# Absorbed query products and the value weights' split moved from the start of the fourth stage to the end of the third

## The chip, the cores and the metric

The kernel runs on all 8 cores of one Trainium2 chip. Every core runs the same program on its own share of the queries and holds all keys itself; no core waits for another. The metric is the device time in microseconds (us) of the slowest core. Engines are named as in the profile: PE is the matmul engine (PEld its weight loads), DVE the vector engine, ACT the scalar engine, POOL GpSimd, SP the engine that issues the DMAs.

## The reference

One layer of a streaming encoder with three groups of heads over 2048 frames and 16 meta tokens, 1024 wide:

```python
def hybrid_layer(x, ...):
    h = rmsnorm(x, g_norm)
    proj = h @ w_in                       # split into q_a, ckv, q_i, ... of the three groups
    y_a = dsa_mixer(q_a, rmsnorm(ckv), ...)   # top-256 keys by an indexer, latent keys and values
    y_b = swa_sink_mixer(q_b, k_b, v_b, ...)  # a band of 128 keys, a sink for each head
    y_c = stick_breaking_mixer(q_c, k_c, v_c) # all earlier keys, products instead of softmax
    return x + concat(y_a * silu(g_a), y_b * silu(g_b), y_c * silu(g_c)) @ w_out

def dsa_mixer(...):
    q_abs = einsum('bthd,rhd->bthr', q, w_uk)      # the absorbed queries: 8 heads, 128 latents
    logits = einsum(q_abs, c_sel) * D_HEAD ** -0.5 - slope * dist
    o_lat  = einsum(softmax(logits), c_sel)
    return einsum('bqhr,rhd->bqhd', o_lat, w_uv)   # values out of the latents
```

The change touches the two small products of `dsa_mixer`: `q_abs` (queries times `w_uk`) and the values (latents times `w_uv`, which this kernel computes ahead, for all keys). Float32 operands of large products are split into a high part in the format fp32r and a low part, value minus high part, and multiplied in three passes.

## The kernel before, in words

A core owns two blocks of 128 queries (g = 0 and 1). The program has five stages. `project_tokens` makes the latents and the core's own projections, `keys_and_choice` the keys of group C and the choice of 256 keys, `stick_breaking` (the **third stage**) mixes group C, `softmax_mixers` (the **fourth**) mixes groups B ("band" steps) and A ("lat" steps), and `project_out` multiplies by `w_out` and normalises. Each engine's program is written out by hand in order; waits on semaphores tie them. The second and third stages share one block of code. Between the third and the fourth, and between the fourth and the fifth, the blocks end: every engine waits until all engines have come to the end, then all start.

PSUM has 8 banks of 512 float32. In the third stage scores fill banks 0 and 1 or 2 and 3 in turn, transposes banks 4 and 5, and the mixed outputs banks 6 and 7.

**End of the third stage.** Its last step, s = S + LAG - 1 = 17, works on head 7 of g = 0: PE waits for DVE's scan of that head (L1685 and L1688), transposes its rows in three groups (L1588), ACT copies each out of PSUM (L1652), and PE multiplies them with the values (L1601). Beside this runs the gate of group C: ACT takes a sigmoid (L1628), POOL multiplies (L1551), ACT writes a high part (L1657), DVE the low part (L1705), and DVE's `gated` (L1699) joins gate and mixed output of g = 0, last of all. SP has issued the loads of the fourth stage by then (L1539, `mixer_loads`); its own last instruction waits until they are in, which the semaphore `next_in` counts.

**Start of the fourth stage.** PE works on `units`, each with a slot of two banks, 0 and 1 or 2 and 3 in turn:
- two "q" units: 4 products each of `wuk` with `q_raw` (L1972). ACT copies them to the high part of `qa` (L2094), DVE subtracts for the low part (L2181).
- "v" units: latents times `wuv_hi` and `wuv_lo` (L1979), 3 products in the first and 6 in each other one; ACT copies them to their places (L2099).
- "band" units: 8 products (L1987), which DVE takes with L2199, 4 times. One "band" step follows every two "v" units in four steps; then come the "lat" steps (L1995).

`wait_slot` keeps a unit back until the unit two before it has been taken, so the first "v" unit waits for the low part of the first "q" unit. The split of `wuv` is made at the start of this stage: ACT writes `wuv_hi` (L2139), POOL subtracts for `wuv_lo` (L1945). ACT then loads the table of the exponential (L2141), runs a warming activation, and writes the high part of group C (L2143), all before it comes to the first "q" unit. DVE makes the masked distances of g = 0 (L2174), a low part (L2254), the two low parts of `qa`, and then the distances of g = 1 (L2174, 2064 columns).

## Time and profile before

| what | us |
|---|---|
| three runs: median (lowest to highest) | 687.64 (685.67 to 690.89) |
| the profiled execution | 687.83 |
| its span on the slowest core, core 3 | 686.1 |
| spans of the other seven cores | 674.4 to 683.0 |

The profiled execution's own time is 1.7 us above its longest span: what lies around the first and the last instruction. The engines of core 3 were busy for 622.0 us (PE, 91% of the span), 422.9 us (DVE), 342.9 us (ACT) and 106.5 us (POOL). A granted clock of 1.00 is TensorE's upper level, 2.4 GHz, and 0.50 the lower, 1.2 GHz; the mean over the span was 0.983 to 0.990 on the eight cores.

### The profile page before, as it was taken

How to read it: one execution, taken by the hardware profiler on the slowest of the kernel's cores; microseconds unless marked ns; L12 is line 12 of the kernel's file. 1: busy time of each engine (PE TensorE's matmuls, PEld its weight loads, DVE VectorE, ACT ScalarE, POOL GpSimd, SP SyncE). 2: the span in 40 equal slices, each digit the busy share in tenths (PEclk: the TensorE clock that was granted, in tenths of full speed). 3: DMA queues.
4: the chain of work that ended last, by engine and by line, in shares of the span. 5: the costliest groups of instructions: out<-in, count | busy, mean ns of one | idle time of the engine just before them, and what ended most of it. 6: DMA issues, size and time to landing. Idle time of an engine off the chain costs nothing. (4 is left out here: it accounts for less than half of the span.)

```text
span 686.1 us, 11612 instructions; the slowest of 8 cores (674.4 to 686.1 us)
## 1 busy us (share of the span) xinstructions
PE 622.0 (91%) x4427; PEld 555.9 (81%) x4427; DVE 422.9 (62%) x710; ACT 342.9 (50%) x658; POOL 106.5 (16%) x95
## 2 busy tenths in 40 slices
PE   2868999997898999999999999899978989999895
PEld 1868999997787899998788888787757979887784
DVE  4662575547745746799999966666764435443344
ACT  4452665646655634144453134575656647556142
POOL 0222131210002110112005222220041510000000
PEclk9999999999999999999999999999999999999899
DMA  8878876633325261223203869799600200000081
GB/s 207 252 233 226 263 204 204 202 102 109 121 78 164 65 166 51 81 99 105 76 1 95 199 159 188 165 259 266 161 1 31 94 32 2 2 1 1 11 298 62
DMA packets 80839, 86.31 MB, mean 126 GB/s; under 512 B 9120, under 2 KB 70112, under 8 KB 79632
## 3 DMA queue, kind: packets, MB, share of 16 engines
q1 hardware_dynamic: 78368, 78.65, 41.2%
q0 software_dynamic: 2416, 6.91, 3.2%
q8 instruction: 36, 0.59, 0.4%
q14 instruction: 19, 0.16, 0.1%
HBM read 61.99 MB, written 18.30 MB: 117 GB/s over the span
## 5 line engine op out<-in xcount | busy, mean ns | idle before, releaser
L134 PE MATMUL first_ps<-h_hi,key_weights 128*128 128x416 f32 (+1 forms) x320 | 86.1, 350 | 2.4 <-PEq L274 1.9
L1077 PE MATMUL first_ps<-key_weights,h_hi 128*128 128x512 f32 (+1 forms) x272 | 85.2, 394 | 0.2 <-DVE m_stage L1305 0.2
L507 PE MATMUL first_ps<-h_hi 128*128 128x256 f32 (+1 forms) x240 | 72.0, 300 | 8.1 <-DVE p_stage L730 5.6
L507 PE MATMUL first_ps<-h_lo,h_hi 128*128 128x256 f32 (+1 forms) x240 | 70.2, 292 | 0.0
L507 PE MATMUL first_ps<-h_hi,h_lo 128*128 128x256 f32 (+1 forms) x240 | 69.7, 291 | 0.0
L134 PEld LDWEIGHTS first_ps<-h_hi,key_weights 128*128 128x128 f32 x320 | 58.7, 188 | 3.1 <-issue 2.9
L1077 PEld LDWEIGHTS first_ps<-key_weights,h_hi 128*128 128x128 f32 (+1 forms) x272 | 49.4, 182 | 13.4 <-issue 0.7
L1258 DVE TENSOR_SCALAR_CACHE_REDUCE plain_ki<-plain_first_keys,m_small 128x2064 f16<-128x2064 f32 x24 | 56.5, 2355 | 0.0
L1685 DVE TENSOR_TENSOR_SCAN m_rem<-m_rem,key_raw 128x1024 f32<-128x1024 f32 x16 | 36.6, 2287 | 31.7 <-ACT m_rem L1638 31.7
L134 PE MATMUL first_ps<-h_lo,key_weights 128*128 128x416 f32 (+1 forms) x160 | 55.9, 349 | 0.0
L507 PEld LDWEIGHTS first_ps<-h_hi 128*128 128x128 f32 x240 | 47.4, 197 | 8.9 <-issue 6.0
L1192 ACT ACTIVATE plain_qi<-m_row,m_small 128x1040 uint8<-128x1040 f32 x24 | 27.9, 1163 | 52.2 <-DVE m_small L1249 43.9
L1077 PE MATMUL first_ps<-key_weights,h_lo 128*128 128x512 f32 (+1 forms) x136 | 53.5, 393 | 0.0
L507 PEld LDWEIGHTS first_ps<-h_hi,h_lo 128*128 128x128 f32 x240 | 47.5, 198 | 0.0
L507 PEld LDWEIGHTS first_ps<-h_lo,h_hi 128*128 128x128 f32 x240 | 47.0, 196 | 0.0
L1995 PE MATMUL mixed_ps<-h_lo,a_qa 128*128 128x344 f32 (+1 forms) x240 | 43.5, 320 | 0.1
L2133 ACT ACTIVATE a_pT<-mixed_ps 128x512 f32<-128x512 f32 (+1 forms) x56 | 31.1, 595 | 24.9 <-PE mixed_ps L2030 17.0
L526 PE MATMUL first_ps<-p_lat_hi,h_hi 128*128 128x192 f32 (+1 forms) x136 | 37.5, 276 | 1.6 <-ACT p_latr L632 1.6
L1187 ACT ACTIVATE first_ps<-first_ps 128x688 f32<-128x688 f32 (+1 forms) x40 | 26.9, 672 | 24.1 <-PE first_ps L1167 23.4
L1995 PEld LDWEIGHTS mixed_ps<-h_lo,a_qa 128*128 128x128 f32 x240 | 34.8, 188 | 4.0 <-issue 1.9
L1125 POOL TENSOR_TENSOR key_weights<-key_raw,key_weights 128x1024 fp32r<-128x1024 f32 x6 | 14.5, 2424 | 145.9 <-ACT key_weights L1183 145.9
L526 PE MATMUL first_ps<-p_lat_hi,h_lo 128*128 128x192 f32 (+1 forms) x136 | 37.2, 273 | 0.0
(267 smaller groups left out, 1419.9 us busy)
## 6 DMA issues: line engine op xcount, KB each, us to landing
p_xt<-in_x SPq DMA_DIRECT2D x16, 512.0 KB, 6.1
plain_h_hi<-in_w_own SPq DMA_DIRECT2D x15, 512.0 KB, 7.3
plain_h_lo<-in_w_own SPq DMA_DIRECT2D x15, 512.0 KB, 6.8
s_k_c<-m_stage SPq DMA_DIRECT2D x32, 208.0 KB, 2.2
h_hi<-s_k_c SPq DMA_DIRECT2D x8, 516.0 KB, 15.1
key_raw<-in_w_key SPq DMA_DIRECT2D x8, 512.0 KB, 4.1
plain_h_lo<-in_w_out SPq DMA_DIRECT2D x8, 512.0 KB, 9.5
plain_h_lo<-plain_h_lo SPq DMA_DIRECT2D x16, 224.0 KB, 2.7
```

What stands on the lines that cost most here:

```text
L134: ins = nc.tensor.matmul(bank[:, 0:c1 - c0], w, h, start=k == 0 and j == 0, stop=k == KT - 1 and j == 2, skip_group_check=True)
L507: ins = nc.tensor.matmul(out, w, h, start=k == 0 and j == 0, stop=k == KT - 1 and j == 2)
L526: ins = nc.tensor.matmul(latent_bank(j), h, w, start=d == 0 and i == 0, stop=d == KT - 1 and i == 2)
L1077: ins = nc.tensor.matmul(out, h, w, start=k == 0 and j == 0, stop=k == KT - 1 and j == 2, skip_group_check=True)
L1125: nc.gpsimd.tensor_tensor(key_weights[:, n % 4, 1], w_raw[:], key_weights[:, n % 4, 0].bitcast(F32), ALU.subtract).then_inc(w_lo_done, 1)
L1187: nc.scalar.activation(slot(n), slot(n), ACT.Relu).then_inc(act_unit, 1)
L1192: nc.scalar.activation(junk, row(0), ACT.Sign, scale=-1.0, bias=mids[:, 0, k:k + 1], accum_out=up[:, 0, k:k + 1]).then_inc(counted, 1)
L1258: chain(nc.vector.tensor_scalar(order, row(1), mids[:, 1, k:k + 1], None, ALU.is_ge, ALU.add, accum_out=up[:, 1, k:k + 1]))
L1685: nc.vector.tensor_tensor_scan(upper[:, ::-1], upper[:, ::-1], hidden[:, ::-1], 1.0, ALU.mult, ALU.max).then_inc(upper_done, 1)
L1995: ins = nc.tensor.matmul(scores_of(u)[:, half, :], qa[:, x, h, q], ca[:, c, a:b], start=j == 0, stop=j == 2)
L2133: nc.scalar.activation(turned(b)[0:n, 0:w], ps[0:n, 4 + b % T_BANKS, 0:w], ACT.Copy).then_inc(act_T, 1)
```

## The change

The two "q" units leave the fourth stage's list. The same 8 products are issued at the end of the third: four ahead of the transposes of the last step, after a wait for the last scores to be taken and for all of `next_in`, into banks 0 and 1; four behind the last value products, into banks 4 and 5. `wuv_hi` is made by ACT at step s = S = 16 of the third stage, `wuv_lo` by DVE (before: POOL) at the same step of its own list. In the fourth stage ACT copies both "q" banks first of all, ahead of the table load; DVE subtracts both low parts ahead of the distances of g = 0, and makes the distances of g = 1 behind the scores of the first step. The slots are swapped, so that the first "v" unit goes to banks 2 and 3 and waits for nothing, and the second, in banks 0 and 1, for the first low part of `qa`. One PSUM tensor of 8 banks serves all stages, where there were two of the same size, one after the other.

```diff
+Q_UNITS = 2
+
+
+def query_bank(ps, i):
+
+    return ps[:, 4 * i:4 * i + 2, :].rearrange("p a b -> p (a b)")
...
+    loads = mixer_loads(t, scr, later)
+    next_loads = sum(dst is not None for _, dst, _ in loads) - 1
...
+        def next_queries(i):
+
+            if i == 0:
+                pe.wait_ge(act_unit, len(units))
+                pe.wait_ge(next_in, 16 * next_loads)
+            else:
+                pe.wait_ge(act_T, len(tr.groups))
+            for m in range(4):
+                h = 4 * i + m
+                nc.tensor.matmul(query_bank(ps, i)[:, MINE * m:MINE * m + MINE], later["wuk"][:, h, :], later["q_raw"][:, h // 2, :],
+                                 start=True, stop=True)
...
         for s in range(S + LAG):
+            if s == S + LAG - 1:
+                next_queries(0)
...
             values(n)
+        next_queries(1)
...
                 high_part(closing[s - LAG - 2])
+            if s == S:
+                act.wait_ge(next_in, 16 * next_loads)
+                nc.scalar.activation(later["wuv_hi"], later["wuv"], ACT.Copy).then_inc(wuv_hi_done, 1)
...
                 gated(closing[s - LAG - 1])
+            if s == S:
+                dve.wait_ge(wuv_hi_done, 1)
+                nc.vector.tensor_tensor(later["wuv_lo"], later["wuv"], later["wuv_hi"].bitcast(F32), ALU.subtract)
...
-    Q_UNITS = 2
-
-    units = [("q", i, None, None) for i in range(Q_UNITS)]
+
+    units = []
...
+        def first_bank(u):
+
+            return 2 * ((u + 1) % SLOTS)
+
         def slot(u):
-            return ps[:, 2 * (u % SLOTS):2 * (u % SLOTS) + 2, :].rearrange("p a b -> p (a b)")
+            return ps[:, first_bank(u):first_bank(u) + 2, :].rearrange("p a b -> p (a b)")
 
         def scores_of(u):
 
             _, _, c0, c1 = units[u]
-            return ps[:, 2 * (u % SLOTS):2 * (u % SLOTS) + 2, 0:(c1 - c0) // 2]
+            return ps[:, first_bank(u):first_bank(u) + 2, 0:(c1 - c0) // 2]
...
             nc.gpsimd.memset(pT_meta[:], 0.0).then_inc(pT_zeroed, 1)
-            pool.wait_ge(wuv_hi_done, 1)
-            nc.gpsimd.tensor_tensor(wuv_lo, wuv, wuv_hi.bitcast(F32), ALU.subtract).then_inc(wuv_lo_done, 1)
...
-                if kind == "q":
-                    for i in range(4):
-                        h = 4 * s + i
-                        ins = nc.tensor.matmul(slot(u)[:, MINE * i:MINE * i + MINE], wuk[:, h, :], q_raw[:, h // 2, :],
-                                               start=True, stop=True)
-                elif kind == "v":
-                    pe.wait_ge(wuv_lo_done, 1)
+                elif first_bank(u) == 0:
+                    pe.wait_ge(qa_lo_done, 1)
...
                     wait_read(b - T_BANKS)
+                else:
+                    pe.wait_ge(qa_lo_done, Q_UNITS)
...
-            nc.scalar.activation(wuv_hi, wuv, ACT.Copy).then_inc(wuv_hi_done, 1)
+            for i in range(Q_UNITS):
+                high_queries(i)
...
+            for i in range(Q_UNITS):
+                low_queries(i)
             distances(0)
 
             dve.wait_ge(stick_hi_done, 1)
             nc.vector.tensor_tensor(y_mixed["c"][:, 1, 0, :], plain["y_c"][:, 1, 0, :], y_mixed["c"][:, 0, 0, :].bitcast(F32), ALU.subtract).then_inc(stick_lo_done, 1)
-            for u in range(Q_UNITS):
-                low_queries(u)
-            distances(1)
             for s in range(S + LAG + 2):
                 if s < S:
                     scores(s)
+                if s == 0:
+                    distances(1)
                 if s - LAG - 3 in closing:
                     low_part(closing[s - LAG - 3])
                 if s - LAG - 1 in closing:
...
-        with nc.psum_tensor("first_ps", [P, 8, BANK], F32) as ps:
+        ps = ctx.enter_context(nc.psum_tensor("ps", [P, 8, BANK], F32))
+        with ExitStack():
```

PE, from the last value products of the seventh head of g = 0 to the start of the fourth stage. `m_rem` are the scanned rows, `m_pT` their transposes, `plain_h_hi` here holds `wuk` and `q_raw`. Before:

```order
L1588 MATMUL first_ps<-eye,m_rem 128x128 x8
L1588 MATMUL first_ps<-eye,m_rem 16x128
L1601 MATMUL first_ps<-m_pT,plain_h_lo 64x128 x16
L1601 MATMUL first_ps<-m_pT_meta,key_raw 64x128 x2
L2467 UNCONDITIONAL_BRANCH
L1963 UNCONDITIONAL_BRANCH
L1972 MATMUL mixed_ps<-plain_h_hi 128x256 x8
L1979 MATMUL mixed_ps<-h_hi,h_lo 128x512 x9
```

After:

```order
L1623 MATMUL ps<-plain_h_hi 128x256 x4
L1597 MATMUL ps<-eye,m_rem 128x128 x8
L1597 MATMUL ps<-eye,m_rem 16x128
L1610 MATMUL ps<-m_pT,plain_h_lo 64x128 x16
L1610 MATMUL ps<-m_pT_meta,key_raw 64x128 x2
L1623 MATMUL ps<-plain_h_hi 128x256 x4
L2495 UNCONDITIONAL_BRANCH
L1991 UNCONDITIONAL_BRANCH
L2003 MATMUL ps<-h_hi,h_lo 128x512 x9
```

The eight products of 256 columns stood behind the block's end and now stand in front of it, half of them ahead of the last eight transposes, which wait for DVE's scan.

ACT, the same stretch. L1628 (after: L1652) is the last gate sigmoid, L1652 (after: L1676) the copies of the transposes. Before:

```order
L1628 ACTIVATE plain_first_keys<-plain_h_hi 128x1024
L1652 ACTIVATE m_pT<-first_ps 128x512 x2
L1652 ACTIVATE m_pT_meta<-first_ps 16x128
L1657 ACTIVATE first_keys<-plain_first_keys 128x512
L2467 UNCONDITIONAL_BRANCH
L2087 UNCONDITIONAL_BRANCH
L2139 ACTIVATE h_hi<-plain_h_hi 128x512
L2141 ACT_TABLE_LOAD
L2141 ACTIVATE a_warm<-eye 128x1
L2143 ACTIVATE first_keys<-plain_first_keys 128x512
L2094 ACTIVATE a_qa<-mixed_ps 128x1024 x2
L2099 ACTIVATE key_raw<-mixed_ps 16x512
```

After:

```order
L1652 ACTIVATE plain_first_keys<-plain_h_hi 128x1024
L1698 ACTIVATE h_hi<-plain_h_hi 128x512
L1676 ACTIVATE m_pT<-ps 128x512 x2
L1676 ACTIVATE m_pT_meta<-ps 16x128
L1681 ACTIVATE first_keys<-plain_first_keys 128x512
L2495 UNCONDITIONAL_BRANCH
L2113 UNCONDITIONAL_BRANCH
L2126 ACTIVATE a_qa<-ps 128x1024 x2
L2168 ACT_TABLE_LOAD
L2168 ACTIVATE a_warm<-eye 128x1
L2170 ACTIVATE first_keys<-plain_first_keys 128x512
L2121 ACTIVATE key_raw<-ps 16x512
```

The copy that makes `wuv_hi` moved to between the last gate sigmoid and the last copies of transposes, and the two copies of `qa` moved to the head of the fourth stage.

DVE, from the third stage's `gated` of g = 1 to its first look at a band unit (L2199, after: L2225). Before:

```order
L1699 SCALAR_TENSOR_TENSOR plain_first_keys<-first_ps,c_v_last,m_gate 128x128 x4
L1705 TENSOR_TENSOR first_keys<-plain_first_keys,first_keys 128x512
L1699 SCALAR_TENSOR_TENSOR plain_first_keys<-first_ps,c_v_last,m_gate 128x128 x4
L2467 UNCONDITIONAL_BRANCH
L2156 UNCONDITIONAL_BRANCH
L2166 MEMSET a_ones 128x64
L2167 TENSOR_SCALAR a_nsink<-plain_h_hi 128x8
L2174 SCALAR_TENSOR_TENSOR plain_h_hi<-plain_h_lo 128x1040
L2254 TENSOR_TENSOR first_keys<-plain_first_keys,first_keys 128x512
L2181 TENSOR_TENSOR a_qa<-mixed_ps,a_qa 128x1024 x2
L2174 SCALAR_TENSOR_TENSOR plain_h_lo<-plain_h_lo 128x2064
L2199 ISA plain_h_hi,a_top<-mixed_ps,plain_h_hi 128x208
```

After:

```order
L1726 SCALAR_TENSOR_TENSOR plain_first_keys<-ps,c_v_last,m_gate 128x128 x4
L1743 TENSOR_TENSOR h_hi<-plain_h_hi,h_hi 128x512
L1732 TENSOR_TENSOR first_keys<-plain_first_keys,first_keys 128x512
L1726 SCALAR_TENSOR_TENSOR plain_first_keys<-ps,c_v_last,m_gate 128x128 x4
L2495 UNCONDITIONAL_BRANCH
L2183 UNCONDITIONAL_BRANCH
L2193 MEMSET a_ones 128x64
L2194 TENSOR_SCALAR a_nsink<-plain_h_hi 128x8
L2207 TENSOR_TENSOR a_qa<-ps,a_qa 128x1024 x2
L2201 SCALAR_TENSOR_TENSOR plain_h_hi<-plain_h_lo 128x1040
L2282 TENSOR_TENSOR first_keys<-plain_first_keys,first_keys 128x512
L2225 ISA plain_h_hi,a_top<-ps,plain_h_hi 128x208
```

DVE gets the subtraction that POOL did (L1743), between `gated` of g = 1 and the low part of group C; in the fourth stage the low parts of `qa` now stand first and only the shorter distances are left ahead of the band unit.

## Rows read from the trace of the kernel before

**Rows 1.** Cores: span, mean granted TensorE clock.

```profile
core 3: 686.1 us, clock 0.983
...
core 6: 683.0 us, clock 0.988
```

**Rows 2.** Windows of core 3: PE, PEld, DVE, ACT, POOL busy, granted clock, DMA.

```profile
504.00:505.00 1.00, 1.00 (x14) 1.00 (x12) 0.00 (x0) 0.23 (x1) 0.68 (x1) 0.50 0.00 0
516.94:640.00 123.06, 116.36 (x1041) 103.31 (x1043) 51.06 (x168) 74.42 (x157) 16.95 (x10) 0.97 0.07 23
```

**Rows 3.** Timeline of core 3, end of the third stage: start, duration, instructions, [idle before].

```profile
498.27 2.82 POOL L1551 TENSOR_TENSOR plain_h_hi<-plain_h_hi,plain_first_keys 128x1024 f32<-128x1024 f32 x1 [43.67 <-ACT plain_first_keys L1628]
...
498.99 2.16 DVE L1688 TENSOR_TENSOR_SCAN m_rem<-m_rem,c_zero 128x16 f32<-128x16 f32 x1
...
501.19 1.06 ACT L1628 ACTIVATE plain_first_keys<-plain_h_hi 128x1024 f32<-128x1024 f32 x1 [1.17 <-POOL plain_h_hi L1551]
...
501.29 1.06 PE L1588 MATMUL first_ps<-eye,m_rem 128*128 128x128 f32 x8 [1.70 <-DVE m_rem L1688]
502.15 1.07 ACT L1652 ACTIVATE m_pT<-first_ps 128x512 f32<-128x512 f32 x2
502.32 2.35 POOL L1551 TENSOR_TENSOR plain_h_hi<-plain_h_hi,plain_first_keys 128x1024 f32<-128x1024 f32 x1 [1.23 <-ACT plain_first_keys L1628]
...
502.99 3.59 PE L1601 MATMUL first_ps<-m_pT,plain_h_lo 128*64 128x128 f32 x32
...
505.43 0.69 DVE L1705 TENSOR_TENSOR first_keys<-plain_first_keys,first_keys 128x512 fp32r<-128x512 f32 x1 [3.27 <-ACT first_keys L1657]
...
506.41 0.39 PE L1601 MATMUL first_ps<-m_pT_meta,key_raw 128*64 128x128 f32 x4
506.85 1.13 DVE L1699 SCALAR_TENSOR_TENSOR plain_first_keys<-first_ps,c_v_last,m_gate 128x128 f32<-128x128 f32 x4 [0.72 <-PE first_ps L1601]
```

**Rows 4.** Timeline of core 3, start of the fourth stage.

```profile
508.27 0.63 ACT L2139 ACTIVATE h_hi<-plain_h_hi 128x512 fp32r<-128x512 f32 x1 [2.87 <-PEq L2467]
508.30 3.69 PE L1972 MATMUL mixed_ps<-plain_h_hi 128*128 128x256 f32 x16 [1.50 <-PEq L2467]
...
508.69 1.24 DVE L2174 SCALAR_TENSOR_TENSOR plain_h_hi<-plain_h_lo 128x1040 f32<-128x1040 bf16 x1
508.92 1.28 ACT L2141 ACT_TABLE_LOAD   x1
...
510.32 0.61 ACT L2143 ACTIVATE first_keys<-plain_first_keys 128x512 fp32r<-128x512 f32 x1
510.84 1.00 ACT L2094 ACTIVATE a_qa<-mixed_ps 128x1024 fp32r<-128x1024 f32 x1
...
511.88 2.42 DVE L2181 TENSOR_TENSOR a_qa<-mixed_ps,a_qa 128x1024 fp32r<-128x1024 f32 x2 [0.22 <-ACT a_qa L2094]
...
515.87 1.04 PE L1987 MATMUL mixed_ps<-h_hi 128*128 128x208 f32 x8
516.06 1.09 ACT L2099 ACTIVATE plain_h_lo<-mixed_ps 128x512 f32<-128x512 f32 x2 [1.32 <-PE mixed_ps L1979]
...
517.20 3.05 PE L1979 MATMUL mixed_ps<-h_hi,h_lo 128*128 128x512 f32 x12 [0.30 <-ACT plain_h_lo L2099]
...
521.21 0.37 DVE L2199 CUSTOM_DVE_ANT_0 plain_h_hi<-mixed_ps,plain_h_hi 128x208 f32<-128x208 f32 x1 [2.42 <-PE mixed_ps L1987]
```

**Rows 5.** Timeline of core 6, PE at the same two places.

```profile
502.36 1.97 PE L1601 MATMUL first_ps<-m_pT,plain_h_lo 128*64 128x128 f32 x32
...
506.86 3.69 PE L1972 MATMUL mixed_ps<-plain_h_hi 128*128 128x256 f32 x16 [2.32 <-PEq L2467]
```

**Rows 6.** Timeline of core 3, SP's queue: the last load of the fourth stage.

```profile
492.43 0.53 SPq L1539 DMA_DIRECT2D plain_h_hi<-in_sinks  x1
```

**Rows 7.** DMA of core 3, 470 to 520 us: KB each, us from issue to landing.

```profile
h_hi<-s_q_b SPq DMA_DIRECT2D x2, 512.0 KB, 12.1
...
plain_h_hi<-in_sinks SPq DMA_DIRECT2D x1, 4.0 KB, 5.6
```

46 lines of the change are left out of this document (20 added, 26 removed).

## The prediction, made blind

> **What bounds the kernel now.** I read the cores first: core 3 sets the time with a span of 686.1 us, core 6 is next with 683.0 [rows 1]; the profiled execution's own time is 687.83, 1.7 above the span. Then the windows: from the first band unit to 640 us PE is busy 116.36 of 123.06 us, DVE 51.06 and ACT 74.42 [rows 2]. So behind the seam of the third and fourth stages PE is the bound, with little slack, and work that starts earlier there ends earlier. The fifth stage starts when the fourth ends and does a fixed amount of work. What the change is worth is therefore read at one point: when PE starts the twelve value products of 517.20 [rows 4], the first work that the change does not reorder. I take that row as the finish line and read the timeline of the seam engine by engine up to it.
>
> In the third stage's last step PE sits idle for 1.70 us, from 499.59 to 501.29, until DVE's last scan ends [rows 3]. Its value products start at 502.99 and the last ends at 506.41 + 0.39 = 506.80. DVE's `gated` ends last, at 506.85 + 1.13 = 507.98, and PE's first product of the next stage starts at 508.30: 0.32 us for the end of the block. In the fourth stage the start of the row at 517.20 lies 8.90 us behind that. In those 8.90 us ACT is what the others wait for: `wuv_hi`, the table, the warming, group C's high part, and only at 510.84 the first copy of `qa`, though PE had made the bank earlier [rows 4].
>
> **The end of the third stage.** *First four products.* PE's 16 records of 128x256 (two for each of 8 products) take 3.69 us [rows 4], so four products take 1.85. They start at 499.59 in the idle stretch and end at 501.44; the transposes, which started at 501.29, start 0.15 later. Nearly all of the 1.85 is hidden by the wait for the scan; without that cover it would cost 1.85.
>
> They now wait for all of `next_in`, and the transposes, copies and values of the last head queue behind. The last load was issued at 492.43 [rows 6] and landed 5.6 us later [rows 7], at 498.0: 1.6 us ahead of PE. I take nothing for it. ACT has the same wait ahead of `wuv_hi` at 502.2, later still.
>
> *`wuv_hi`.* ACT ends the gate sigmoid at 501.19 + 1.06 and its copies start at 502.15 [rows 3], overlapping by 0.1. The new activation, 0.63 us long [rows 4], goes in front of them and delays them by 0.63 less that overlap, 0.55. PE's transposes are then done at 501.44 + 1.06 = 502.50, ahead of ACT, so ACT's delay alone counts: values start at 503.55.
>
> *The values' speed.* On core 3 the 32 value products took 3.59 us; on core 6 the same 32 took 1.97 [rows 3, 5]. On core 3 the granted clock was 0.50 beside them [rows 2], and the fall came behind the idle 1.70 us. That idle stretch is now filled with products, so I take 1.97 for core 3: values end at 503.55 + 1.97 + 0.2 = 505.75 (0.2 is what lay between the two rows' ends, 506.58 and 506.80). The Trainium skill ("TensorE: Matmul & The Clock Gate", What's actually happening) says that "the default state is throttled, and activity releases the throttle"; by that rule, the trace agrees.
>
> *Last four products.* Another 1.85 behind the values: PE ends at 507.60.
>
> *`wuv_lo` on DVE.* 0.69 us by the row of the same size, L1705 [rows 3], with 3.27 us idle in front of that row. It could hold back POOL's last gate multiply, or be held by it. The trace shows such a hold: a scan of 16 columns took 2.16 us and ended at 501.15, just behind POOL's multiply, which ended at 501.09 [rows 3]. POOL's next multiply starts at 502.32 and `wuv_hi` is done only at about 502.8, so POOL is first, DVE is held until 504.67 and done at 505.36, still ahead of L1705 at 505.43. Cost 0; were DVE first, POOL would be 0.69 late and so would DVE's chain.
> The Trainium skill has this as a rule ("SBUF — State Buffer", Who interferes with whom): a DVE instruction with two SBUF inputs and a GpSimd one that reads SBUF exclude each other, and the second to issue waits for the first. It speaks against moving the subtraction from POOL to DVE beside a multiply of POOL. By it the sum changes by 0 in the order above and by at most the 0.35 worked out next in the other; I keep 0.
>
> *Which ends last.* DVE: L1705 ends at 506.12, then `gated` of 1.13: 507.25, since the values are there by 505.75. PE ends at 507.60 and so ends the block (with DVE 0.69 late it would be 507.94, 0.35 more). With 0.32 for the end of the block PE restarts at 507.92, 0.4 earlier than 508.30. On core 6, whose values were fast already, the values end 0.55 later than before: 504.54 + 0.55 + 1.85 + 0.32 gives 507.26 against 506.86 [rows 5] (504.54 is the end of its last value product, worked out as 502.36 + 1.97 + 0.2): 0.4 later. So this part is worth -0.4 on core 3 and costs +0.4 on the others.
>
> No row shows how a block ends behind PE. The lower bound is 0 (PE restarts at once), the upper twice DVE's 0.32, should the emptying of PE's pipeline come on top; I take 0.32, the nearest row, and keep -0.3 to +0.3 for the range.
>
> **The start of the fourth stage.** Times now count from ACT's start (508.27 before). ACT: two copies of `qa` of 1.00 [rows 4], 2.0; table load and warming, from 508.92 to 510.32, 1.40: 3.40; group C's high part, from 510.32 to 510.84, 0.52: 3.92; the first v copy, half of a pair's 1.09, 0.55: 4.47; the second v unit's pair, 1.09, less an overlap of 0.1: 5.5. Before, that last copy ended at 517.15 - 508.27 = 8.88.
>
> PE keeps up: the first v unit runs at 0; the second waits for the first low part of `qa`, 1.0 + 2.42/2 = 2.2, and takes 6 x 0.25 = 1.5 by the row of 12 in 3.05: 3.7, ahead of ACT's 4.4. The band unit starts at 4.5 and takes 1.04: 5.55, and the twelve value products follow at 5.55 instead of 8.90: **-3.35**. ACT and PE come within 0.1 of each other here, so neither has more to give. The bounds: if PE had to wait for nothing but ACT's second copy, 5.5; if ACT's items did not overlap at all, 5.9: -3.0 to -3.4.
>
> DVE: low parts until 3.45, distances of g = 0 (1.24) until 4.7, group C's low part, 0.69, until 5.4, and the band unit is there at 5.55: just in time. The distances of g = 1, moved behind the first scores, take 1.24 x 2064/1040 = 2.5; DVE was idle for 2.42 at that place [rows 4]. They make the second band scores 0 to 0.3 late, and what comes next on PE waited for ACT, so 0. SP's load of a `w_out` tile waits for them; its product is wanted only in the last stages. POOL is left with nothing to do there, at no gain: nobody waited for it longer than for `qa`.
>
> One PSUM tensor in place of two at the same banks: 0. The 8 products, the copies and subtractions are the same in number.
>
> **The sum.** Core 3: -0.4 - 3.35 = -3.75, so 687.83 - 3.75 = 684.1. By core 6's terms +0.4 - 3.35 = -2.95, which from the median of 687.64 (0.19 under the profiled execution) gives 684.7. Core 3 keeps its lead over core 6 (3.1 us, of which this takes 0.8), but in other executions the slowest core need not be one with a low clock there, so I take -3.35 from the median: **684.3 us**.
>
> **The rivals.**
> 1. *The low clock comes back in the thinner restart.* PE now has idle stretches of about 1.3 us behind the first v unit and 0.8 behind the second, and 1.04 us of work between the latter and the block's end. For: on core 3 a clock of 0.50 followed an idle stretch of 1.70 us [rows 2, 3]; against: the two long idle stretches, 1.70 and the block's end (1.50; 2.32 on core 6 [rows 5]), are gone, and core 6 had both and no fall in its products. Price: 3.59 - 1.97 = 1.6, so 685.9.
> 2. *More low clock is saved.* PE idles again ahead of the next value products, behind 521 us, and at the end of the fourth stage, and the clock can fall there too. Earlier work meets such a fall at another place, or not at all: one fall less is another 1.6, so 682.7. Nothing in the rows says which way this goes, so its chance is small.
> 3. *The gain of the restart is given back.* If the block's end behind PE's products costs 1 us more, or DVE's tight chain holds the band unit by as much: -2: 685.7. It decides if a scan or a gate ends later than PE on DVE.
> 4. *Slower: PE waits for the loads.* The four products at 499.59 wait for every load, with the last head queued behind. 512 KB loads of the same queue took 12.1 us to land where the last took 5.6 [rows 7]. Landing 12.1 us behind 492.43 is 504.5: PE loses 4.9 us, the gain of 3.35 is gone, and the kernel is at 689.2. It decides against the change from a landing 1.6 + 3.4 = 5.0 us later than the one shown. Against it: the last loads are small and the queue was empty then.
> 5. *The change does nothing to the end*, if a wait of PE in the fourth stage sits on something that started before the seam. Against: after the finish line all inputs are on the core.
>
> **How the numbers follow.** Forecast 0.62 (683.0 to 685.8); rival 1 0.15; rival 2 0.08; rival 3 0.08; rival 4 0.04; rival 5 0.03. The three runs before lay from 685.67 to 690.89, and the median after will carry about a microsecond of that. The range takes in rivals 1, 2 and 3 with it: 681.8 to 687.4. A change of 1% is 6.9 us, about what a measurement of this kernel can tell from no change; the terms reach it on no side alone. Faster by over 1% needs two more falls of the clock saved and luck in the runs, 0.06; slower by over 1% needs rival 4 at its worst, 0.03; within 1%, 0.91.
>
> **What would show it.** Right: four products between 499 and 501.5 (by core 3's clock) and a wait of the last transposes that is nearly gone; clock 1.00 beside the last values; the block's end set by PE; ACT's first activation of the fourth stage a copy of `qa`; 5.5 us from restart to the twelve value products. Wrong: an idle stretch of PE on a load ahead of the four products; a granted clock of 0.50 between the v units and the band unit; more than 6 us from restart to the twelve products; a restart later than the one before by more than 0.6.

## The result, and the profile after

| | runs | median, us | lowest to highest |
|---|---|---|---|
| before | 14 | 687.58 | 685.25 to 701.44 |
| changed | 14 | 682.58 | 680.0 to 723.01 |

The ratio is 0.992, with a 95% interval of 0.9901 to 0.9939: 4.2 to 6.8 us of 687.6, about 5 us by the medians; a few disturbed runs, such as those that took over 700 us, are not in the ratio. Forecast were 684.3 us, 3.3 less than before, and a range of 681.8 to 687.4. So the time lies in the range, but 1.7 us below the forecast, and the forecast's 3.3 us lies outside the measured interval. The profiled execution took 684.64 us. Five of its cores, each with its span and mean granted clock:

```profile
core 0: 678.1 us, clock 0.988
core 1: 668.9 us, clock 0.989
core 2: 672.1 us, clock 0.993
core 3: 675.9 us, clock 0.989
...
core 5: 682.9 us, clock 0.988
```

Core 3 led before by 3.1 us [rows 1]; now it is core 5. So one core cannot be set against the same core. I mark four points on every core instead: the start of DVE's last 1024-column scan in the third stage (**scan**), the first DVE instruction of the fourth stage (**restart**), the first record of the twelve value products (**twelve**, the prediction's finish line), and the first activation of the fifth stage (**fifth**). The **seam** is what lies from scan to twelve. A **fall** is a stretch of a few microseconds in which the granted clock is 0.50.

**An undisturbed core.** The timeline of core 1 after, over the end of the third stage; columns are start, duration, engine, line and tiles, and in brackets the idle time before and who ended it. It answers to [rows 3] and [rows 5]:

```profile
488.08 2.29 DVE L1712 TENSOR_TENSOR_SCAN m_rem<-m_rem,key_raw 128x1024 f32<-128x1024 f32 x1 [2.81 <-ACT m_rem L1662]
488.37 1.06 ACT L1652 ACTIVATE plain_first_keys<-plain_h_hi 128x1024 f32<-128x1024 f32 x1 [0.17 <-DMA plain_h_hi<-s_gate]
...
490.85 1.89 PE L1623 MATMUL ps<-plain_h_hi 128*128 128x256 f32 x8
...
492.72 1.06 PE L1597 MATMUL ps<-eye,m_rem 128*128 128x128 f32 x8
493.58 0.61 ACT L1698 ACTIVATE h_hi<-plain_h_hi 128x512 fp32r<-128x512 f32 x1
493.76 2.37 POOL L1560 TENSOR_TENSOR plain_h_hi<-plain_h_hi,plain_first_keys 128x1024 f32<-128x1024 f32 x1 [1.23 <-ACT plain_first_keys L1652]
494.10 1.06 ACT L1676 ACTIVATE m_pT<-ps 128x512 f32<-128x512 f32 x2
494.23 2.44 DVE L1743 TENSOR_TENSOR h_hi<-plain_h_hi,h_hi 128x512 fp32r<-128x512 f32 x1 [0.63 <-ACT h_hi L1698]
494.73 0.09 PEld L1597 LDWEIGHTS ps<-eye,m_rem 128*16 128x16 f32 x1 [1.18 <-ACT m_pT L1676]
...
494.94 1.97 PE L1610 MATMUL ps<-m_pT,plain_h_lo 128*64 128x128 f32 x32
```

The four products took 1.89 us, forecast 1.85, and fill the idle 1.70 of [rows 3] and more: the transposes show no wait at all. `wuv_hi` stands between the gate sigmoid and the copies. `wuv_lo` (L1743) was held: 2.44 us where the row of the same size in [rows 3] has 0.69, and it ends at 496.67, 0.54 behind POOL's multiply (493.76 + 2.37 = 496.13); the prediction had this hold and its cost of 0. The Trainium skill ("SBUF — State Buffer", Who interferes with whom) calls the port pair that DVE and GpSimd share "an exclusive lock"; by that rule, the trace agrees. DVE's next work (L1732) starts at 496.88 and had waited 0.21 for ACT, so the hold cost nothing.

The same core at the start of the fourth stage. It answers to [rows 4]:

```profile
499.33 1.94 ACT L2126 ACTIVATE a_qa<-ps 128x1024 fp32r<-128x1024 f32 x2 [2.48 <-PEq L2495]
499.35 0.93 PE L2003 MATMUL ps<-h_hi,h_lo 128*128 128x512 f32 x3 [0.30 <-PEq L2495]
...
500.45 2.36 DVE L2207 TENSOR_TENSOR a_qa<-ps,a_qa 128x1024 fp32r<-128x1024 f32 x2 [0.75 <-ACT a_qa L2126]
501.28 1.28 ACT L2168 ACT_TABLE_LOAD   x1
501.74 1.66 PE L2003 MATMUL ps<-h_hi,h_lo 128*128 128x512 f32 x6 [1.45 <-DVE a_qa L2207]
...
503.83 1.15 PE L2011 MATMUL ps<-h_hi 128*128 128x208 f32 x8 [0.43 <-ACT key_raw L2121]
...
504.81 3.18 PE L2003 MATMUL ps<-h_hi,h_lo 128*128 128x512 f32 x12
...
506.79 2.30 DVE L2201 SCALAR_TENSOR_TENSOR plain_h_lo<-plain_h_lo 128x2064 f32<-128x2064 bf16 x1
...
510.48 3.05 PE L2003 MATMUL ps<-h_hi,h_lo 128*128 128x512 f32 x12 [1.61 <-ACT plain_h_lo L2121]
```

ACT copies `qa` first; PE ends the block and waits 0.30 for it (forecast 0.32); the twelve value products follow 504.81 - 499.35 = 5.46 behind PE's first product (forecast 5.55). The moved distances of g = 1 (L2201, 2.30 us) lie beside PE's work; the value products behind them wait for ACT, as before. I call the idle stretch ahead of these (1.61 here) the **second idle stretch**.

**The slowest core.** Core 5, the same stretch of the third stage:

```profile
492.78 0.43 SPq L1548 DMA_DIRECT2D plain_h_hi<-s_gate  x1
...
500.12 1.06 ACT L1652 ACTIVATE plain_first_keys<-plain_h_hi 128x1024 f32<-128x1024 f32 x1 [5.36 <-DMA plain_h_hi<-s_gate]
501.08 1.06 ACT L1676 ACTIVATE m_pT<-ps 128x512 f32<-128x512 f32 x2
...
501.71 0.38 PE L1597 MATMUL ps<-eye,m_rem 128*16 128x128 f32 x1 [4.34 <-ACT m_pT L1676]
...
505.36 2.02 PE L1597 MATMUL ps<-eye,m_rem 128*128 128x128 f32 x9
```

ACT's gate sigmoid waits 5.36 us for a load of 1024 KB that was issued at 492.78. The copies of transposes are queued behind the sigmoid, and PE behind those: 4.34 us idle, and then a low clock, as the granted clock (the third number from the right) of this window of core 5 shows:

```profile
503.00:507.00 4.00, 4.00 (x15) 3.14 (x13) 1.68 (x1) 2.12 (x3) 2.77 (x2) 0.54 0.00 0
```

The wait is an old one, for the gate, not one that the change added. On core 1 the same load ended a wait of 0.17. Core 1 issued it earlier:

```profile
481.77 0.43 SPq L1548 DMA_DIRECT2D plain_h_hi<-s_gate  x1
```

That is 6.3 us ahead of its scan; core 5's issue is 1.9 us ahead of its own (494.64). The time from issue to landing differs less: 6.6 and 7.3 us.

**All cores.** Times between the points, the least of the eight cores and their mean:

| kernel | scan to restart | restart to twelve | twelve to fifth | scan to fifth |
|---|---|---|---|---|
| before | 10.87; 10.98 | 8.85; 9.70 | 128.85; 130.47 | 150.21; 151.15 |
| changed | 11.31; 12.55 | 5.42; 5.53 | 128.82; 129.06 | 145.55; 147.14 |

A core that nothing disturbs needs 10.88 + 8.85 + 128.85 = 148.58 before (on one core of e7, below, 148.59 was measured) and 11.31 + 5.42 + 128.84 = 145.57 after: **3.0 us less**, +0.43 at the end of the third stage and -3.43 in the restart. The prediction had +0.4 and -3.35 for such a core. But before, no core was undisturbed: they stood 151.15 - 148.58 = 2.57 us above that on average. There were 13 falls on the eight cores, at least one on each: one at the end of the third stage, four behind the block's end, three behind the second idle stretch and five at the end of the fourth stage. Twelve of them made their core 1.6 to 1.7 us longer; the first, core 3's of [rows 3], 0.8. After, the mean stands 1.57 above: 1.24 from late gate loads on four cores (1.11, 1.48, 5.81 and 1.50 beyond 11.31, over 8) and 0.33 from two falls outside of them (core 4 in the restart, 0.85; core 0 at the end of the fourth stage, 1.7). So of the mean's 4.0 us, 3.0 are the change's own terms, about 2.2 are falls that no longer come, and 1.24 is lost to the gate load in this execution. The mean of the cores is not the metric, which takes the slowest; that its 4.0 and the median's 5.0 are close is no proof of either.

### The profile page after: what moved, and what is told of

It reads as the page before. It is cut to its first block and busy times, and to the rows that moved or that the text cites. A ratio compares the mean times of both kernels' runs of the same rounds, so it can differ in the third digit from the quotient of the medians.

```text
span 682.9 us, 11607 instructions; the slowest of 8 cores (668.9 to 682.9 us)
## 1 busy us (share of the span) xinstructions
PE 617.6 (90%) x4427; PEld 550.8 (81%) x4427; DVE 421.0 (62%) x711; ACT 342.3 (50%) x658; POOL 103.9 (15%) x94
## 5 line engine op out<-in xcount | busy, mean ns | idle before, releaser
L134 PE MATMUL ps<-h_hi,key_weights 128*128 128x416 f32 (+1 forms) x320 | 86.2, 350 | 2.4 <-PEq L274 1.9
L1077 PE MATMUL ps<-key_weights,h_hi 128*128 128x512 f32 (+1 forms) x272 | 85.3, 395 | 0.2 <-DVE m_stage L1305 0.2
L507 PE MATMUL ps<-h_hi 128*128 128x256 f32 (+1 forms) x240 | 71.7, 299 | 9.2 <-DVE p_stage L730 6.7
L507 PE MATMUL ps<-h_lo,h_hi 128*128 128x256 f32 (+1 forms) x240 | 69.9, 291 | 0.0
L507 PE MATMUL ps<-h_hi,h_lo 128*128 128x256 f32 (+1 forms) x240 | 69.3, 289 | 0.0
L134 PEld LDWEIGHTS ps<-h_hi,key_weights 128*128 128x128 f32 x320 | 58.7, 188 | 3.2 <-issue 2.9
L1077 PEld LDWEIGHTS ps<-key_weights,h_hi 128*128 128x128 f32 (+1 forms) x272 | 49.4, 183 | 13.8 <-issue 0.7
L134 PE MATMUL ps<-h_lo,key_weights 128*128 128x416 f32 (+1 forms) x160 | 55.9, 349 | 0.0
L507 PEld LDWEIGHTS ps<-h_hi 128*128 128x128 f32 x240 | 47.2, 196 | 10.2 <-issue 7.3
L1077 PE MATMUL ps<-key_weights,h_lo 128*128 128x512 f32 (+1 forms) x136 | 53.4, 392 | 0.0
```

Of the source, the lines that this page charges most:

```text
L134: ins = nc.tensor.matmul(bank[:, 0:c1 - c0], w, h, start=k == 0 and j == 0, stop=k == KT - 1 and j == 2, skip_group_check=True)
L507: ins = nc.tensor.matmul(out, w, h, start=k == 0 and j == 0, stop=k == KT - 1 and j == 2)
L1077: ins = nc.tensor.matmul(out, h, w, start=k == 0 and j == 0, stop=k == KT - 1 and j == 2, skip_group_check=True)
```

## The experiments

The theory: (a) the restart is short because ACT and PE come to the query products' results at once; (b) the end of the third stage costs 0.43 because `wuv_hi` stands in front of ACT's copies; (c) the surplus is clock falls that the new order avoids. Rivals: the surplus comes from filling PE's idle time with any products; the four products would cost nothing behind the values either; the length of an idle stretch alone decides on falls. Twelve kernels ran, in three groups on one chip each, and each ratio is to runs of the kernel before in its own group. The times of the third and fourth columns are the least of the eight cores, and the last column is their mean, all from one profiled execution. In the profiled executions of e1 to e4 all cores had a granted clock of 0.81 for 30 to 76 us, in those of e9 and e6 to e8 cores 0 to 3 for 20 to 40 us, and in the others none. All of this lay outside the time from scan to fifth: it is in the ratios, and not in the last three columns.

| kernel | ratio (95%) | scan to restart | restart to twelve | mean, scan to fifth |
|---|---|---|---|---|
| e1 | 0.9966 (0.9938, 0.9995) | 10.89 | 8.86 | 150.88 |
| e2 | 0.9931 (0.9907, 0.9955) | 10.88 | 5.94 | 147.34 |
| e3 | 0.9983 (0.9951, 1.0016) | 10.88 | 8.85 | 151.88 |
| e4 | 0.9972 (0.9942, 1.0001) | 13.03 | 5.42 | 149.71 |
| e9, changed kernel again | 0.9906 (0.9883, 0.9930) | 11.31 | 5.42 | 146.25 |
| e6 | 0.9901 (0.9876, 0.9926) | 11.31 | 5.42 | 145.79 |
| e7 | 0.9968 (0.9949, 0.9987) | 10.87 | 8.84 | 150.52 |
| e8 | 0.9909 (0.9882, 0.9936) | 11.31 | 5.42 | 146.96 |
| e5 | 0.9954 (0.9927, 0.9981) | 11.31 | 8.18 | 149.43 |
| e14 | 0.9918 (0.9890, 0.9946) | 11.31 | 5.42 | 148.14 |
| e12 | 0.9888 (0.9845, 0.9930) | 10.90 | 5.42 | 145.38 |
| e13 | 0.9862 (0.9828, 0.9897) | 10.89 | 5.42 | 145.18 |

**e1: products in the idle stretch, nothing moved.** The kernel before, with four query products whose results nobody reads ahead of the last transposes.

```diff
         for s in range(S + LAG):
+            if s == S + LAG - 1:
+                next_queries(0)
```

> The kernel before with four more products of the queries ahead of the last transposes of the third stage, where PE idles for 1.70 us; their results are overwritten, the fourth stage makes them again. Nothing else is changed, so only the idle stretch of PE is filled. Two theories for the 5.0 us that the change gained where the sum of its parts gave 3.35: (A) the rest is clock: every core of the kernel before but one had a stretch of 3.4 us at a granted clock of 0.50 within the 30 us from the last scan, because PE idles there; filling the idle stretch takes part of these away. Then this kernel is 0.5 to 1.5 us faster than before, with fewer cores that have such a stretch there, and DVE scan to restart unchanged at 10.9 us on a core. (B) the rest is chance or comes with the restart: then this kernel is at the time of before within 0.5 us, or 0.1 slower.

The end of the third stage did not move (10.89), and no core had a low clock there. But the falls came one idle stretch later, behind the block's end, on five of eight cores (before: four). Core 1 of e1, PE:

```profile
499.84 1.05 PE L1597 MATMUL first_ps<-eye,m_rem 128*128 128x128 f32 x8
...
506.05 5.38 PE L1992 MATMUL mixed_ps<-plain_h_hi 128*128 128x256 f32 x16 [2.34 <-PEq L2487]
```

5.38 us where [rows 5] has 3.69 for the same 16 records. The mean from scan to fifth gained 0.3 us in this execution, where the kernel before had had only one fall at the filled place. The ratio says more, 0.4 to 4.3 us, but it also carries the time at 0.81; how much the filler gains by itself stays open.

What the filler does to the clock beside the last values shows over all fourteen kernels. Where PE's idle stretch of 1.70 us is left open (before, e3, e7, e4) and the gate's load is in time, the clock fell there on 8 of 25 cores, at 0.2 to 2.9 us each; where it is filled (e1 and the others with the new seam) on none of 68. That the next stretch takes over such a fall is not shown: five falls behind the block's end for four are too few to tell.

**e2: the query products alone.** The changed kernel with the split of `wuv` back at the start of the fourth stage.

```diff
-            if s == S:
-                act.wait_ge(next_in, 16 * next_loads)
-                nc.scalar.activation(later["wuv_hi"], later["wuv"], ACT.Copy).then_inc(wuv_hi_done, 1)
...
+            nc.scalar.activation(wuv_hi, wuv, ACT.Copy).then_inc(wuv_hi_done, 1)
             for i in range(Q_UNITS):
                 high_queries(i)
```

> The changed kernel with the split of the value weights left at the start of the fourth stage, as before: ACT makes the high part ahead of the two copies of the queries, POOL the low part. Theory A (what pays is that ACT and DVE find the query products ready): restart to the twelve value products 5.42 + 0.63 = 6.0 to 6.3 us instead of 5.42, the end of the third stage 0.4 to 0.5 shorter than in the changed kernel where PE ends it, so 0 to 0.5 slower than the changed kernel, some 4 to 5 faster than before. Rival (the split moved off the start is what frees ACT): restart to the twelve value products 8 us or more, and no more than 1.5 us faster than before.

The seam's two parts together need 10.88 + 5.94 = 16.82 at the least, the changed kernel 11.31 + 5.42 = 16.73. So undisturbed, the query products and ACT's order bring 2.91 of the 3.00, and the split's move gives 0.52 in the restart and takes 0.43 at the end of the stage. What the move does bring is in the falls. (The distances of g = 1 and the swapped banks are as in the changed kernel here and in e5; no run takes these two back alone.) PE of e2, core 0 and then core 4, each behind the block's end:

```profile
506.76 3.90 PE L2001 MATMUL ps<-h_hi,h_lo 128*128 128x512 f32 x9 [2.41 <-POOL h_hi L1972]
```

```profile
503.79 2.55 PE L2001 MATMUL ps<-h_hi,h_lo 128*128 128x512 f32 x9 [2.40 <-POOL h_hi L1972]
```

The same nine products behind the same wait for POOL, at a low clock on core 0 and not on core 4. Five of eight cores had it, and it made their restart 0.9 to 1.1 longer; in the changed kernel and e9 one of 16 had a fall in the restart.

**e3: the split alone.** The kernel before, with `wuv_hi` and `wuv_lo` made in the third stage.

```diff
+            if s == S:
+                act.wait_ge(next_in, 16 * next_loads)
+                nc.scalar.activation(later["wuv_hi"], later["wuv"], ACT.Copy).then_inc(wuv_hi_done, 1)
...
-            nc.scalar.activation(wuv_hi, wuv, ACT.Copy).then_inc(wuv_hi_done, 1)
```

> The kernel before with the split of the value weights alone made in the third stage, by ACT and DVE; the queries stay in the fourth. Theory A: the second query bank is ready only 3.7 us behind the restart, ACT's copy of it and DVE's low part end at the time of before, so restart to the twelve value products stays at 8.7 to 8.9 us and the time at that of before within 0.5. Rival (the split is what pays): ACT reaches the first query copy 0.63 earlier and the twelve value products follow 0.6 or more earlier: 8.2 us or less.

Nothing gained: 8.85 from restart to twelve. At the end of the third stage four cores whose gate load was in time had a low clock beside the last values, and needed 1.06 or 1.37 more than the undisturbed 10.88. The time is that of the kernel before. In e3 `wuv_hi` stands in front of ACT's copies, in e2 four products stand behind the values, and both keep 10.88: only the two together make PE so late that it ends the block, at 11.31.

**e4: all eight products behind the values.** The changed kernel, with the four of the idle stretch put next to the other four.

```diff
-            if s == S + LAG - 1:
-                next_queries(0)
...
+        next_queries(0)
         next_queries(1)
```

> The changed kernel with all eight query products behind the last value products of the third stage, none in PE's idle stretch ahead of the last transposes. Both theories: PE ends the block 1.7 us later than in the changed kernel (1.85 less the 0.15 by which the transposes come earlier), scan to restart 13.0 instead of 11.3 us on a core whose gate load is in time; restart to the twelve value products stays 5.42. Theory A (the filled stretch also keeps the clock up) adds to this: clock stretches of 0.50 near the last value products come back on two or more cores, so 2.2 to 3.5 us slower than the changed kernel; theory B: 1.5 to 1.9 slower.

13.03 from scan to restart for 11.31, so 1.72 more. PE of core 1:

```profile
504.03 3.72 PE L1623 MATMUL ps<-plain_h_hi 128*128 128x256 f32 x16
508.05 0.93 PE L2002 MATMUL ps<-h_hi,h_lo 128*128 128x512 f32 x3 [0.30 <-PEq L2494]
```

All 3.72 us lie bare in front of the block's end. That is the cover in the prediction: four products at 1.85 cost 0.15 in the idle stretch and 1.72 more outside it. The falls came back too: in the restart on three cores, behind the second idle stretch on one, and beside the last values, behind the 1.70 us that are idle again, on two of the five cores whose gate load was in time. Core 2:

```profile
497.04 1.06 PE L1597 MATMUL ps<-eye,m_rem 128*128 128x128 f32 x8 [1.69 <-DVE m_rem L1714]
...
499.36 3.68 PE L1610 MATMUL ps<-m_pT,plain_h_lo 128*64 128x128 f32 x32
```

With 1.97 us for these 32 on an undisturbed core, this fall alone cost 1.7, and as the products behind it were slow too, 2.85 in all. Three more cores had a late gate load. More than half of the gain was gone (0.9972 for 0.992).

**e9: the changed kernel again**, beside e6 to e8.

> The changed kernel once more, beside the next three on the same chip. Open is why, on four of its eight cores, ACT waited for the load of the gates ahead of the last copies (scan to restart 12.4 to 17.1 us instead of 11.31), which no core of the kernel before showed. If that comes with the change, it is seen again on three or more cores; if it is the chance of one execution, on none or one. Restart to the twelve value products 5.42, at most one fall of the clock 15 us behind the restart on eight cores; 4.5 to 5.5 us faster than before.

0.9906; the mean from scan to fifth is 146.25, with late gate loads on two cores and two falls. Over the executions that the ratio takes, the mean span of all eight cores was 675.8 for 681.1 us: 5.4 less, so the surplus over 3.0 is not a matter of the slowest core alone.

**e6: the gate's load first.** The changed kernel; SP issues the gate's load ahead of those of group B's keys and values.

```diff
-    after = 4
+    loads.append((5, at["gate"], scr["gate"][:, :, 0:8, :].rearrange("g p c q -> p g c q")))
+    after = 5
```

> The changed kernel with the load of the gates issued ahead of the loads of group B's keys and values, instead of behind them. If the late gate load is what makes scan to restart longer than 11.31 us on some cores, all eight cores show 11.3 to 11.4, and the kernel is 0.5 to 2 us faster than the changed kernel, as the slowest core is one of those. If another thing holds ACT, or the group B loads now come late for the products ahead of the last transposes, scan to restart stays above 12 on several cores or PE idles ahead of those products, and the time is that of the changed kernel or above.

Core 6, the issue and the sigmoid:

```profile
480.23 0.60 SPq L1548 DMA_DIRECT2D plain_h_hi<-s_gate  x1
...
500.24 1.04 ACT L1652 ACTIVATE plain_first_keys<-plain_h_hi 128x1024 f32<-128x1024 f32 x1
```

No wait for the load, and 11.31 on all eight cores; so too with e12 and e13, which have the same edit: 0 of 24 cores late. In the other kernels with the new seam it was 15 of 56, in those with the old one (before, e1, e3, e7) 4 of 32. Over these 88 cores the load landed 5.1 to 7.7 us behind its issue; what differs is the issue, 0.6 to 5.2 us ahead of the scan on the 19 late cores and 4.4 to 9.0 on the others. SP's whole queue is late there: on core 5 of the changed kernel the first of group B's loads went out 13.6 us ahead of the scan, on core 1 19.2. Why is not shown. The time is 0.9901 for 0.9906: the late load was on the slowest core in the first profile of the changed kernel, but it is not so often that the median shows it.

**e7: a filled second idle stretch.** The kernel before, with four unused products behind the second band unit, where PE idled for 1.71 us ahead of the next value products.

```diff
+                if kind == "band" and s == 1:
+                    for i in range(4):
+                        nc.tensor.matmul(ps[:, 4 + i % 2, :], ca[:, 0, 0:P], wuv_hi, start=True, stop=True)
```

> The kernel before with four more products (their results are not used) behind the second band unit, where PE idles for 1.71 us some 13 us behind the restart; nothing else. In the three kernels with the old start of the fourth stage this stretch was followed by a clock of 0.50 on 13 of 24 cores, in the three with the new start, where it is 1.6 us long, on 2 of 24. Theory C (that difference is part of the gain: the new order makes this idle stretch a little shorter, and the clock stays up): the falls 15 us behind the restart vanish on all cores, and the kernel is 0.7 to 1.7 us faster than before. Theory B (chance): falls at the same rate elsewhere instead, time of before within 0.5.

This is the stretch of the surplus. In the kernel before, core 3:

```profile
522.88 4.60 PE L1979 MATMUL mixed_ps<-h_hi,h_lo 128*128 128x512 f32 x12 [1.71 <-ACT plain_h_lo L2099]
```

4.60 for the 3.05 of [rows 4]. The clock fell there on 14 of 24 cores of before, e1 and e3, and on none of e7's eight. Seven of the eight then need 128.84 to 128.89 from twelve to fifth. Fourteen falls of 1.6 us on 24 cores are 0.9 us a core, and the mean span of the eight cores, over the executions of the ratio, was 1.0 less than the kernel before's.

**e8: a filled restart.** The changed kernel, with four unused products between the first and the second value unit.

```diff
+                    for i in range(4):
+                        nc.tensor.matmul(ps[:, 6 + i % 2, :], ca[:, 0, 0:P], wuv_hi, start=True, stop=True)
```

> The changed kernel with four more products (results not used) between the first and the second value unit of the fourth stage, where PE waits 1.46 us for the low part of the queries; nothing else. In the three kernels with the new start the clock fell 1.4 to 3 us behind the restart on 9 of 24 cores, at 0.9 to 1.6 us each. Filled, these falls vanish: restart to the twelve value products 5.42 to 5.6 on every core, and 0 to 0.8 us faster than the changed kernel. Rival (the added products hold the second value unit back, or the falls move to the next idle stretch): 6 us or more, not faster.

No core had a fall in the restart (5.42 on all eight). Unfilled, with PE idle for 1.45 us at this place, one of the changed kernel's eight cores had one, and none in e9 and e6. Time as the changed kernel's: rival 1 has little to take there.

**e5: ACT's old order in the restart.**

```diff
-            for i in range(Q_UNITS):
-                high_queries(i)
...
             nc.scalar.activation(warm[:], eye[:, 0:1], ACT.Exp)
...
+            for i in range(Q_UNITS):
+                high_queries(i)
```

> The changed kernel with one thing undone: ACT at the start of the fourth stage makes its table load, the warming activation and group C's high part ahead of the two copies of qa, as the kernel before did (without wuv_hi, which stays in the third stage). My theory is that the restart is short because ACT comes to qa at once. It expects DVE's low part of the first qa bank 1.9 to 2.0 us later, the first twelve value products at 6.7 to 7.0 us behind the restart instead of 5.42, the third to fourth seam's other parts as in the changed kernel, and a time 1.3 to 1.6 us above the changed kernel's, near 0.9930 of the kernel before. The rival, that the products' place alone carries the restart and ACT's order is hidden behind PE's and DVE's work, expects 5.4 to 5.6 us and the changed kernel's time.

8.18 to 8.62 from restart to twelve, more than either account gave. Core 1, and below it the granted clock of the same core:

```profile
507.59 1.28 ACT L2165 ACT_TABLE_LOAD   x1 [2.47 <-PEq L2494]
...
509.51 1.92 ACT L2126 ACTIVATE a_qa<-ps 128x1024 fp32r<-128x1024 f32 x2
510.61 2.36 DVE L2206 TENSOR_TENSOR a_qa<-ps,a_qa 128x1024 fp32r<-128x1024 f32 x2 [2.63 <-ACT a_qa L2126]
...
511.89 2.93 PE L2003 MATMUL ps<-h_hi,h_lo 128*128 128x512 f32 x6 [3.33 <-DVE a_qa L2206]
```

```profile
513.00:514.00 1.00, 1.00 (x4) 0.80 (x3) 1.00 (x1) 0.00 (x0) 0.00 (x0) 0.50 0.00 0
```

ACT is 1.9 late, as expected, and PE's wait grows from 1.45 to 3.33 us. Behind it the clock was low on all eight cores (the six products take 2.93 for 1.66), and what lies beyond 5.42 + 1.9 = 7.3, which is 0.9 to 1.3, is the clock's. So part (a) holds, and rival 1's mechanism is real: with 1.45 us idle there in place of 3.33 the changed kernel escapes it on seven of eight cores, and e9 on all.

**e14: the second idle stretch made longer.**

```diff
+                if i == 3:
+                    nc.scalar.activation(warm[:, 1:P + 1], eye[:], ACT.Copy)
```

> The changed kernel with one more activation on ACT (128x128, about 0.2 us, into an unused tile) ahead of its copy of the fourth value unit, which the idle stretch behind the first twelve value products waits for. Nothing else changes. The stretch should grow from 1.60 us to about 1.8. At this place the clock fell on 14 of 24 cores where the stretch was 1.71 us (old start of the stage) and on 2 of 48 where it was 1.60 (new start). Theory A, that the length of this stretch decides: the fall is back on 3 or more of 8 cores, each costing about 1.7 us there, and the time is 0.2 to 1.5 us above the changed kernel's. Theory B, that what went before (the order of the start of the stage) decides and the length has nothing to do with it: at most 1 of 8 cores falls there, and the time is at most 0.2 us above.

PE of core 0, and then of core 4:

```profile
509.20 4.61 PE L2003 MATMUL ps<-h_hi,h_lo 128*128 128x512 f32 x12 [1.81 <-ACT plain_h_lo L2123]
```

```profile
513.80 3.05 PE L2003 MATMUL ps<-h_hi,h_lo 128*128 128x512 f32 x12 [1.81 <-ACT plain_h_lo L2123]
```

The stretch is 1.81, and the fall is back on five of eight cores, where eight kernels with the new order (changed, e2, e4, e9, e6, e8, e12, e13) have 2 in 64. Those two are the clearer when each core is counted by its own stretch, for in e2, e4 and e5 a fall or a delay in the restart brought twelve cores back to 1.71:

| second idle stretch | falls behind it |
|---|---|
| 1.52 to 1.65 | 0 of 60 |
| 1.71 or 1.72 | 17 of 36 |
| 1.75 to 1.83 | 5 of 8 |

On this count the length of the stretch decides whether a fall comes at all, and 0.1 us is enough: theory A. But the falls at the end of the fourth stage, behind an idle stretch of 1.56 us that this edit does not touch, also rose, to four of eight. The mean of the profiled cores shows the price, 148.14 for e9's 146.25; the ratios, 0.9918 and 0.9906, are too close to tell the kernels apart.

**e12: `wuv_hi` behind the copies**, on top of e6.

```diff
             if s - LAG - 2 in closing:
                 high_part(closing[s - LAG - 2])
-            if s == S:
+            if s == S + LAG - 1:
                 act.wait_ge(next_in, 16 * next_loads)
```

> The changed kernel with two moves: the gate's load goes out ahead of those of group B's keys and values, and ACT makes wuv_hi behind its last copies of transposes and behind group C's high part instead of ahead of the copies. My theory puts the 0.43 us by which the end of the third stage is longer than before on wuv_hi in front of the copies: it expects 10.8 to 11.0 us from the last scan to the restart instead of 11.31, if wuv_lo, now later too, ends on DVE ahead of the gated output, and a time 0.3 to 0.5 us below that of the kernel with the gate's load first, near 0.9895 of the kernel before. The rival, that the four query products behind the values set the block's end, whatever ACT does: 11.3 us again. A second rival: wuv_lo comes so late that DVE ends the block, 11.6 us or more.

10.90 to 10.92 on all eight cores: all but 0.02 to 0.04 of the 0.43 is gone, and with e2 and e3 (b) is shown. In the row for the first wait on PE behind the transposes, core 1 of e12 has

```profile
499.55 0.09 PEld L1597 LDWEIGHTS ps<-eye,m_rem 128*16 128x16 f32 x1 [0.67 <-ACT m_pT L1676]
...
501.88 1.99 PE L1623 MATMUL ps<-plain_h_hi 128*128 128x256 f32 x8
...
502.84 1.12 DVE L1726 SCALAR_TENSOR_TENSOR plain_first_keys<-ps,c_v_last,m_gate 128x128 f32<-128x128 f32 x4
...
504.28 0.93 PE L2003 MATMUL ps<-h_hi,h_lo 128*128 128x512 f32 x3 [0.41 <-PEq L2495]
```

0.67 for the 1.18 of the changed kernel. PE ends at 503.87 and DVE at 503.96, so DVE now ends the block, and there is nothing more to win from PE alone.

**e13: the end of the fourth stage filled**, on top of e12: four unused products ahead of the last transposes.

```diff
+                if s == S + LAG - 1:
+                    pe.wait_ge(dve_unit, taken_by_dve[-1])
+                    for i in range(4):
+                        nc.tensor.matmul(ps[:, i % 2, :], ca[:, 0, 0:P], wuv_hi, start=True, stop=True)
```

> The kernel with the gate's load first and wuv_hi behind the copies, and four more products whose results nobody reads, into two free banks, ahead of the last transposes of the fourth stage, where PE is idle for 1.56 us. At the end of the fourth stage the clock fell on 8 of 48 cores in the kernels with the new start. If falls there follow on that idle stretch, they are gone (0 of 8), and the time is 0 to 0.5 us below that of the same kernel without the four products, more in an execution in which its slowest core had the fall. If the products only cost their own time, it is 0 to 0.4 us above.

PE of core 5 of e9 (a fall behind the idle stretch), and then of core 7 of e13:

```profile
626.45 1.06 PE L2056 MATMUL ps<-eye,plain_h_hi 128*128 128x128 f32 x8 [1.56 <-ACT a_pT_meta L2159]
...
627.97 3.63 PE L2078 MATMUL ps<-a_pT,plain_h_lo 128*64 128x128 f32 x32
```

```profile
631.14 1.06 PE L2056 MATMUL ps<-eye,plain_h_hi 128*128 128x128 f32 x8 [0.63 <-ACT a_pT_meta L2163]
...
632.66 1.97 PE L2078 MATMUL ps<-a_pT,plain_h_lo 128*64 128x128 f32 x32
```

No core of the eight fell there, and all need 145.16 to 145.21 from scan to fifth: the undisturbed time. With 678.75 us, 0.9862, e13 beats both kernels; its interval lies wholly below the changed kernel's of the first comparison (0.9901 to 0.9939), though not below e9's. Against e12 alone the gain is not separated by the intervals, and with falls on 8 of 48 cores without the filler, none in eight has a chance of 0.23 of its own.

## Why the prediction was right, and where its size was off

- *Four products in the idle stretch*: 1.89 us, hidden; e4 gives the price without the cover, 1.71. Right.
- *The wait for the loads*: `next_in` never held PE by more than 0.1, as said. But I looked only at the last load. The 1024 KB gate load, issued three loads ahead of the last and wanted by an old wait of ACT, was nearly late on core 1 (0.17) and late on four cores. Rival 4 asked the right question of the wrong waiter: its price would have been 4.9 us, core 5 paid 5.81, through ACT. And the new wait was not safe either: on the four late cores the last load landed 3.0 to 6.4 us behind the scan, where PE on an undisturbed core starts the four products at 2.77. It cost nothing there only because ACT's wait had already held PE for longer; in e6, e12 and e13 the last load was in by 2.7 on all 24 cores. Whether late loads really come more often since the change (15 of 56 cores for 4 of 32) stays open: e7, with the old seam, had it on three.
- *`wuv_hi` in front of the copies*: +0.4 forecast, +0.43 measured, cause shown by e12, together with the four products behind the values.
- *`wuv_lo`, held by POOL*: 2.44 us, cost 0. Right.
- *PE ends the block, 0.32 behind it*: 0.30. Right.
- *The restart*: -3.35 forecast, -3.43 measured. The shares are e2's: the query products with ACT's order bring 2.91 of it.
- *The finish line*: right for one thing, the work behind it is the same; but not its duration. Twelve to fifth went from a mean of 130.47 to 129.06.

**The mis-sized term** is the clock. The sum put -0.8 for one core's slow values beside a forecast that counted from the median with none, and left rival 2 ("one fall less is another 1.6, so 682.7") at 0.08, since "nothing in the rows says which way this goes". The time came out at 682.58, below the likeliest case's own range of 683.0 to 685.8; that it lies in the wider range is owed to the room given to the rivals. The trace did say something: every one of the eight cores of the kernel before had a fall between scan and fifth, and four of the eight had one on the query products behind the block's end, a place that the change empties. The cores that I had read closely were two. Over all eight, falls cost 2.57 us a core before and 0.33 to 0.42 in the two profiles of the changed kernel, a term of -2.2 that the sum lacked.

Why the second stretch got shorter can be read on core 1. The twelve products of the row at 504.81 take 3.18 us where [rows 4] has 3.05, for the loading of the last six products' weights waits for DVE's look at the first band unit:

```profile
506.33 1.23 PEld L2003 LDWEIGHTS ps<-h_hi,h_lo 128*128 128x128 f32 x6 [0.32 <-DVE a_top L2225]
```

In the old order PE had waited 0.30 for ACT ahead of the twelve, and DVE was done in time. The stretch ends at the same point in both, 5.67 us behind twelve, so PE's delay of 0.1 comes off the idle stretch. This is luck as seen from the prediction: a small wait of PE, which its working did not have, keeps the clock up.

Part of it remains unexplained. Of the kernel before's 13 falls, five lay at the end of the fourth stage, and one after: 0.8 of the 2.2 us, at a stretch of 1.56 us that the change leaves as it is. Over more kernels it is 12 of 32 cores with the old start of the fourth stage and 8 of 48 with the new. With the old start, cores that had fallen behind the second stretch had 9 of these in 14, the others 3 in 18, as if the one fall helped the other to come; no run tests it.

## What to carry to other kernels

Read the granted clock on every core, not on the slowest two, and count the falls in each idle stretch of the matmul engine: a change that fills or shortens such a stretch earns them on top of its critical path. Count them core by core, against the stretch that each core really had. Work put into an engine's list at a seam is free only if nothing that others wait for stands behind it: put a conversion behind such copies. And when a change touches the loads, look at each load's own reader: the large one in the middle can be wanted earlier than the last.
